# A delta-net inverse whose products move 64 of 128 columns

## The diff under test

At level s, in every run of 2s columns, `BX` can differ from zero in the first s only, and `Y` changes in the last s only. The products move only these 64 columns and write them side by side into PSUM; the copy and the subtractions take 192 elements per group in place of 384. Because `BX` is now written in part, GpSimd sets all of it to zero ahead of each level (`blank_bx`, with a signal that ScalarE's copy waits for). `LEVELS` is [1, 2, 4, 8, 16, 32, 64], `HALF` is 64.

```diff
+        blank = sb("blank", [P, 1])
+        def blocks(x, l, odd):
+            return x.rearrange("p (b o s) -> p b o s", o=2, s=LEVELS[l])[:, :, odd, :]
+        def packed(x, l):
+            return x.rearrange("p (b s) -> p b s", s=LEVELS[l])
 ...
 # TensorE
-  mm = nc.tensor.matmul(A[t][:, CK * (c % 3):CK * (c % 3) + CK], BT[:, l % 2, s], X[:, s],
-                        start=True, stop=True)
+  mm = nc.tensor.matmul(A[t][:, HALF * (c % 3):HALF * (c % 3) + HALF], BT[:, l % 2, s],
+                        blocks(X[:, s], l, 0), start=True, stop=True)
 ...
-  mm = nc.tensor.matmul(B[t][:, CK * (c % 3):CK * (c % 3) + CK], BX[:, s], Y[:, s], ...)
+  to = slice(HALF * (c % 3), HALF * (c % 3) + HALF)
+  mm = nc.tensor.matmul(B[t][:, to], BX[:, s], blocks(Y[:, s], l, 1), start=True, stop=True)
   if l < len(LEVELS) - 1:
-    mm = nc.tensor.matmul(A[t][:, CK * (c % 3):CK * (c % 3) + CK], Y[:, s], BX[:, s], ...)
+    mm = nc.tensor.matmul(A[t][:, to], Y[:, s], blocks(BX[:, s], l, 0), start=True, stop=True)
 ...
 # ScalarE
   act.wait_ge(bx_mm.sem, bx_mm.at(3 * (l - 1) + t + 1, h))
-  nc.scalar.activation(c3(BX, t), A[t][:, 0:384], ACT.Copy).then_inc(bx_ready.sem, 1)
+  act.wait_ge(bx_blank.sem, bx_blank.at(3 * (l - 1) + t + 1, h))
+  nc.scalar.activation(blocks(c3(BX, t), l, 0), packed(A[t][:, 0:192], l), ACT.Copy).then_inc(bx_ready.sem, 1)
 ...
 # GpSimd
+  def blank_bx(t):
+      nc.gpsimd.tensor_tensor(c3(BX, t), blank[:, :].to_broadcast([P, 384]), blank[:, :].to_broadcast([P, 384]),
+                              ALU.add).then_inc(bx_blank.sem, 1)
   with pool.Fori(0, DN_HEADS) as h:
       pool.wait_ge(lt_ready.sem, lt_ready.at(1, h))
+      for t in range(3):
+          blank_bx(t)
       for l in range(len(LEVELS)):
           if l >= 2:
               ...
+          if l >= 3:
+              for t in range(3):
+                  pool.wait_ge(yx_mm.sem, yx_mm.at(3 * (l - 3) + t + 1, h))
+                  blank_bx(t)
           nc.gpsimd.tensor_tensor(BT[:, l % 2, :]..., LT[:, :]..., const["level"][:, l:l + 1, :]..., ALU.mult)
+      for l in (len(LEVELS) - 2,):
+          for t in range(3):
+              pool.wait_ge(yx_mm.sem, yx_mm.at(3 * (l - 1) + t + 1, h))
+              blank_bx(t)
 ...
 # VectorE
-  nc.vector.tensor_tensor(c3(X, t), c3(X, t), A[t][:, 0:384], ALU.subtract)
+  x = blocks(c3(X, t), l, 0)
+  nc.vector.tensor_tensor(x, x, packed(A[t][:, 0:192], l), ALU.subtract)
-  nc.vector.tensor_tensor(c3(Y, t), c3(Y, t), B[t][:, 0:384], ALU.subtract).then_inc(y_ready.sem, 1)
+  y = blocks(c3(Y, t), l, 1)
+  nc.vector.tensor_tensor(y, y, packed(B[t][:, 0:192], l), ALU.subtract).then_inc(y_ready.sem, 1)
```

More of the change, by code:

```diff
@@ L411, in delta_net @@
         bx_ready = signal("bx_ready", 18)
+        bx_blank = signal("bx_blank", 18)
         yx_mm = signal("yx_product", 18)
@@ L421, in delta_net @@
         o_normed, o_done = signal("o_normed", 1, 1, True), signal("o_done", 1, 1, True)
-        zeroed = signal("zeroed")
+        zeroed, blank_made = signal("zeroed"), signal("blank_made")
+        blank = sb("blank", [P, 1])
         LAST = DN_HEADS - 1
@@ L577, in corrections @@
                                 s = slice(CK * c, CK * c + CK)
-                                mm = nc.tensor.matmul(B[t][:, CK * (c % 3):CK * (c % 3) + CK], BX[:, s], Y[:, s],
-                                                      start=True, stop=True)
+                                to = slice(HALF * (c % 3), HALF * (c % 3) + HALF)
+                                mm = nc.tensor.matmul(B[t][:, to], BX[:, s], blocks(Y[:, s], l, 1), start=True, stop=True)
                                 if l < len(LEVELS) - 1:
-                                    mm = nc.tensor.matmul(A[t][:, CK * (c % 3):CK * (c % 3) + CK], Y[:, s], BX[:, s],
-                                                          start=True, stop=True)
+                                    mm = nc.tensor.matmul(A[t][:, to], Y[:, s], blocks(BX[:, s], l, 0), start=True, stop=True)
                             mm.then_inc(yx_mm.sem, 1)
@@ L772, in _ @@
                 nc.gpsimd.memset(ro[:, :], 1.0)
+                nc.gpsimd.memset(blank[:, :], 0.0).then_inc(blank_made.sem, 1)
+                def blank_bx(t):
+                    nc.gpsimd.tensor_tensor(c3(BX, t), blank[:, :].to_broadcast([P, 384]), blank[:, :].to_broadcast([P, 384]),
+                                            ALU.add).then_inc(bx_blank.sem, 1)
                 nc.gpsimd.memset(cbuf[:, :, 0:3], 0.0).then_inc(zeroed.sem, 1)
                 pool.wait_ge(started.sem, started.at(3))
+                pool.wait_ge(blank_made.sem, 1)
                 with pool.Fori(0, DN_HEADS) as h:
                     pool.wait_ge(lt_ready.sem, lt_ready.at(1, h))
+                    for t in range(3):
+                        blank_bx(t)
                     for l in range(len(LEVELS)):
```

## The program it belongs to

```python
lower = jnp.where(strict, jnp.einsum('nbhid,nbhjd->nbhij', kb, k) * decay, 0.0)
rhs = jnp.concatenate([v * beta[..., None], kb * jnp.exp(gc)[..., None]], axis=-1)
uw = lax.linalg.triangular_solve(jnp.eye(CHUNK, dtype=f32) + lower, rhs,
                                 left_side=True, lower=True, unit_diagonal=True)
```

## The kernel as it stood

| | |
|---|---|
| time, median of 3 runs | 5662.15 us (5655.19 to 5670.77) |
| time of the profiled execution | 5645.43 us |
| its span | 5643.6 us |
| PE busy in the span | 4734.4 us (84%) |
| DVE busy | 3211.3 us (57%) |
| POOL busy | 1733.4 us (31%) |
| ACT busy | 1561.6 us (28%) |

### One profiled run, no edit

One profiled execution on the slowest core, in us unless ns is written; L12 is line 12 of the kernel. 1 busy time (PEld: TensorE's weight loads), 2 busy tenths in 40 slices (PEclk: granted clock), 3 DMA queues, 4 the chain that ended last, 5 costly groups with the idle time before them and its releaser, 6 DMA issues. The chain is left out here.

```text
span 5643.6 us, 75351 instructions
## 1 busy us (share of the span) xinstructions
PE 4734.4 (84%) x28237; PEld 4252.3 (75%) x28237; DVE 3211.3 (57%) x6524; ACT 1561.6 (28%) x2965; POOL 1733.4 (31%) x999
## 2 busy tenths in 40 slices
PE   5999999997878586777683666799999999999996
PEld 3777777775656485757683556799999999999996
DVE  2344444442555311221219999577778877777787
ACT  1233222222232211111200444233333333333332
POOL 0111111110111221202210434455555555555552
PEclk8999999997989798898886888899999999999998
DMA  1000000000111302141220244888888888888885
GB/s 66 24 27 27 24 23 27 27 13 35 47 39 39 141 34 82 58 148 37 94 79 25 75 134 119 283 287 291 284 290 295 289 287 289 299 287 281 289 297 194
DMA packets 299961, 802.45 MB, mean 142 GB/s; under 512 B 43584, under 2 KB 188992, under 8 KB 245696
## 3 DMA queue, kind: packets, MB, share of 16 engines
q0 software_dynamic: 55296, 402.68, 20.2%
q1 hardware_dynamic: 207552, 350.36, 18.0%
q10 hardware_dynamic: 36864, 46.15, 2.5%
HBM read 709.22 MB, written 89.89 MB: 142 GB/s over the span
## 5 line engine op out<-in xcount | busy, mean ns | idle before, releaser
L126 PE MATMUL psum_banks<-f_dense_hi,exp_u_hi 128*128 128x352 f32 x2048 | 665.7, 325 | 77.0 <-POOL exp_u_lo L2212 59.6
L2221 POOL DMA_INDIRECT residual<-in_peer_rows,pick_index x384 | 515.6, 1343 | 574.4 <-DVE psum_banks L2430 508.5
L2418 DVE CUSTOM_DVE_ANT_0 residual<-residual,f_rows 128x1024 f32<-128x1024 f32 x384 | 659.8, 1718 | 45.1 <-DMA residual<-in_peer_rows,pick_index 44.4
L126 PE MATMUL psum_banks<-exp_hidden_hi,exp_v_hi 128*128 128x352 f32 x2048 | 661.7, 323 | 7.8 <-issue 7.1
L127 PE MATMUL psum_banks<-f_dense_lo,exp_u_hi 128*128 128x352 f32 x2048 | 661.9, 323 | 0.0
L128 PE MATMUL psum_banks<-f_dense_hi,exp_u_lo 128*128 128x352 f32 x2048 | 661.7, 323 | 0.0
L127 PE MATMUL psum_banks<-exp_hidden_lo,exp_v_hi 128*128 128x352 f32 x2048 | 659.9, 322 | 0.0
L128 PE MATMUL psum_banks<-exp_hidden_hi,exp_v_lo 128*128 128x352 f32 x2048 | 659.7, 322 | 0.0
L476 PE MATMUL psum_banks<-x_normed,dn_weights 128*128 128x384 f32 (+1 forms) x1536 | 528.6, 487 | 13.1 <-DMA dn_conv_w<-in_dn_conv_w 13.1
L2430 DVE SCALAR_TENSOR_TENSOR psum_banks<-residual,exp_coefs,psum_banks 128x1024 f32<-128x1024 f32 x381 | 487.3, 1279 | 0.0
L784 POOL TENSOR_TENSOR dn_block<-dn_lower,dn_level_masks 128x1152 f32<-128x1152 f32 x56 | 146.8, 2628 | 1005.2 <-DVE dn_lower L862 892.8
(11 more groups left out here) (480 smaller groups left out, 9348.0 us busy)
## 6 DMA issues: line engine op xcount, KB each, us to landing
exp_stage<-in_peer_u SPq DMA_DIRECT2D x128, 512.0 KB, 4.8
exp_stage<-in_peer_v SPq DMA_DIRECT2D x128, 512.0 KB, 3.8
exp_gates<-expert_gates ACTq DMA_DIRECT2D x256, 176.0 KB, 4.5
expert_gates<-route_gates SPq DMA_DIRECT2D x5, 8192.0 KB, 31.2
dn_weights<-in_w_dn SPq DMA_DIRECT2D x8, 2048.0 KB, 7.3
retrieval_q<-w_pq_stage SPq DMA_DIRECT2D x16, 576.0 KB, 2.8
residual<-retrieval_q SPq DMA_DIRECT2D x9, 1024.0 KB, 5.9
heads<-mixed_heads SPq DMA_DIRECT2D x16, 544.0 KB, 8.8
```

The source lines that it names most:

```text
L126: nc.tensor.matmul(out, w[0], x[0], start=start, stop=False)
L2221: nc.gpsimd.indirect_dma_start(slot[:, n % SLOTS, :, :].rearrange("p x n -> p (x n)"), None, d["peer_rows"], bass.IndirectOffsetOnAxis(ap= ...
L2418: nc.vector.tensor_tensor_reduce(u, u, xg[:, g, :], 1.0, 0.0, ALU.mult, ALU.add, dots[:, r:r + 1]).then_inc(dotted.sem, 1)
```

## On the chip

The kernel now needs 4.8% more time.

| | before | after |
|---|---|---|
| time, median | 5662.53 us (4 runs) | 5933.52 us (5918.27 to 5950.94, 4 runs) |
| ratio, 95% interval | | 1.0479 (1.0445 to 1.0513) |
| span of the profiled execution | 5643.6 us | 5926.3 us |
| TensorE's mean granted clock | 0.917 of 2.4 GHz | 0.872 |
| from one head's inverse to the next (mean of 7) | 147.08 us | 180.91 us |

The account below looks back on a forecast made before the run. TensorE was taken as the bound, by its passes' spacing and not their columns. Clears 2.85, last update -0.2 and longer idle 0.2 us a head, times 8, gave 23 us more: 5684 us, range 5668 to 5700.

Parts of the forecast that it names:

- TensorE is bound by its passes and not by their columns; 64 columns leave a pass at 0.112 us: Inverse's products: a one-column pass costs 0.113 us, so spacing was taken as the weight load's, 0.112 us a pass.
- So 54 passes take the same 6.07 us a level: Each inverse level: 18 passes each of L567, L578 and L581 fill 6.07 us without a gap, also with 64 columns.
- The longer idle prolongs the slow passes behind it, by 0.2 us a head: Start of each inverse: TensorE's longer idle may prolong the slow passes behind it (L554's nine took 2.15 us), 0.2 us a head.
- GpSimd's three clears ahead of a head's first block lie on the path, at 0.95 us each, 2.85 us a head; the later ones fit under a level: Between dn_lower and each head's first block: clears add 2.85 us a head; later, 2.85 + 2.6 = 5.45 us fits under 6.07.
- The halved copies and updates are hidden, but for 0.2 us at a head's end: Inverse levels: halved copies and updates lie under the passes, except a head's last update (L887, 0.55 us), worth about 0.2 us.
- If a pass became shorter, GpSimd would set the period and the kernel would be faster: Inverse levels: with shorter passes, GpSimd sets 5.2 us a level, saving 35 us against some 21, near 5648 us; faster 0.07.

## Looking back

### Why the prediction was wrong

The main cause: TensorE's clock. Ahead of each head's inverse TensorE is idle, and the granted clock falls to 0.50 (1.2 GHz). In the kernel before, the products with 128 columns that follow bring it back to 1.00 (2.4 GHz) within the first of six levels. With 64 columns it stayed at 0.50 through all six levels of all 8 heads, 66 us each, though TensorE was busy for 65.4 us of them. A level took 11.52 us in place of 6.07 us. Per head that is 66.0 - 36.0 = 30.0 us in the six levels, 2.3 us of longer idle time ahead of them, and 1.5 us left, which the scan's start can account for (it still ran at 0.51 for 4.6 us; it was not measured apart): 33.8 us a head, 271 us in 8 heads, the measured 5662.5 to 5933.5 us. With 128 columns in the products and all the rest of the change kept, the kernel took 1.0023 of the time before (1.0009 to 1.0036), against 1.0479 with 64 columns.

The forecast was 5684 us, range 5668 to 5700, slower by 0.4%. Its steps:

- *TensorE is bound by its passes and not by their columns; 64 columns leave a pass at 0.112 us.* Right at full clock: with the clock held up by added products ahead of the inverse, a level of 64-column passes took 6.03 us, and with 128 columns in the changed kernel it took 6.03 us too. So the columns do not set the spacing. That the weight load does, as the forecast took it, is likely, since each pass has one, but it was not tried apart. The Trainium skill ("TensorE: Matmul & The Clock Gate", Back-to-back issue gap) says that in a stream of weight load and matmul pairs both set the spacing. In these traces the matmul's part does not show: 0.113 us from pass to pass with one column, 0.1117 us with 64 and 0.1117 us with 128.
- *So 54 passes take the same 6.07 us a level.* Here it failed. The step took the spacing from rows at full clock and forgot that these passes had to bring that clock about. The measured level was 11.52 us, because at 1.2 GHz the spacing is 0.213 us. The 36 one-column passes that it leaned on began at full clock, behind other work and not behind an idle stretch; and they were themselves the warning, for the clock fell to 0.50 under or just behind them in each of the 8 heads of the kernel before, with no idle time at all (in the third head from 1.00 to 0.50 while they ran).
- *The longer idle prolongs the slow passes behind it, by 0.2 us a head.* This is the mis-sized term of the sum. The slow stretch was seen (nine transposes in 2.15 us) and treated as a price of fixed length. It lasts until the work behind it raises the clock; it cost some 31 us a head.
- *GpSimd's three clears ahead of a head's first block lie on the path, at 0.95 us each, 2.85 us a head; the later ones fit under a level.* Right in kind, a little large: 0.82 us each, and TensorE's idle time grew by 2.3 us. The later ones were hidden: with them in place, levels at full clock took 6.03 us.
- *The halved copies and updates are hidden, but for 0.2 us at a head's end.* Right: the update fell from 0.55 to 0.35 us, TensorE's wait at the end from 0.82 to 0.62 us, and with the products wide the levels took 6.03 us.
- *If a pass became shorter, GpSimd would set the period and the kernel would be faster.* No pass became shorter, so the case did not come up.

Two runs show that the state of the clock, and nothing else of the change, makes a level long. With four 512-column products put into the middle of each inverse, the same 64-column passes took 11.5 us a level in front of them and 6.0 us behind. With only the first level's products at 128 columns, the other five levels ran at a clock of 1.00 with 64 columns, and the heads were 148.51 us apart instead of 180.91 us. It is not the moment of the fall alone: in the first head of these two runs the idle time was the same 5.6 us and the clock fell 2.5 us ahead of the nine 128-column transposes that open the inverse, and with a wide first level it was back within that level, while with narrow products it stayed at 0.50 up to the burst. Once up, the clock stayed up under the 64-column passes in every inverse of every run.

One thing stays open. With the clears for a head's first level made behind the head before, so that the idle time was 3.32 us again, four heads of 8 ran slow and four ran at full clock, in alternation (5787 us). The narrow passes, or the nine transposes ahead of them, can thus bring the clock back in some heads. The four fast heads are those in which the clock fell within 0.2 us of the first transpose; in the slow ones it fell 2.1 us ahead or 0.7 us behind. That goes with the outcome, but it was not tried on purpose. In the changed kernel itself the heads are 180.9 us apart and the clock fell 2.6 us ahead of the transposes in every one, so its eight slow heads are one case eight times over, and 271 us is not a general price of narrow products.

### What to carry to other kernels

Where each pass has its own weight load, halving its columns may save nothing: look in the profile for a pass with few columns and read its distance to the next, and the granted clock under it as well. A price read at full clock holds only if the clock is there: ahead of a change to a stretch that follows an idle time, read the granted clock by stretch, see which work brings it back, and do not thin out that work. Here it would do to keep the first level wide, or to fill the idle time: in one run each that took 5684 us and 5667 us, against 5934 us. Neither came below the kernel before (5657 us and 5649 us beside them), since the narrow passes are no shorter.

### What the runs showed of the hardware

- The lower clock outlasted continuous work: 308 passes of mostly 64 columns, 65.4 us busy out of 66.0, at a granted clock of 0.50, in 8 heads of 8. The Trainium skill ("TensorE: Matmul & The Clock Gate", The HAM clock gate) lets sustained matmul activity release the lower clock. That fits the 128-column passes here, which did so within the first level, but not these; the measurement decides.
- The same passes held a clock of 1.00 for a whole inverse, 35 us, when they started at it. So either level of the clock lasted under one and the same instruction stream: the run in which a head's first clears were made behind the head before shows both side by side, in four slow and four fast heads.
- An idle time of 3.32 us was enough for the clock to be at 0.50 behind it in the kernel before; with 0.52 us, behind products added ahead of the inverse, it stayed at 1.00.
- The clock fell without any idle time too: under or just behind 36 one-column passes that ran back to back, in all 8 heads of the kernel before, 2.7 to 4.3 us after the first of them. The 64-column passes did not let it fall in 36 us.
